# Six plain units at the start of a feed forward, a new order of VectorE's sums, and a third pair of banks

**Trace summary.** How to read it: one execution, slowest core, us unless ns; L and a number is a source line. 1 busy time by engine, 2 the same in 40 slices (tenths; PEclk the granted TensorE clock), 3 DMA queues, 4 the chain that set the end, 5 groups by cost and what they waited for, 6 DMA issues and landing times. The chain is left out here.

```text
span 1932.9 us, 35791 instructions
## 1 busy us (share of the span) xinstructions
PE 1849.7 (96%) x13586; PEld 1549.0 (80%) x13586; DVE 1315.7 (68%) x2221; ACT 719.1 (37%) x1426; POOL 690.5 (36%) x556
## 2 busy tenths in 40 slices
PE   7999999899799999999999999599999999999999
PEld 5997887566587777777777787599999999877776
DVE  5655777777467567656766656988888888654565
ACT  5544444454344444444445122232323223211110
POOL 4663323100145332323234333554554545212211
PEclk9999999899899999999999999799999999999999
DMA  5665222844201243322331312122232222333222
GB/s 186 201 217 155 99 89 78 175 103 103 68 14 23 66 150 93 96 60 62 82 87 52 117 66 66 36 75 88 69 96 70 87 79 69 130 141 141 82 79 103
DMA packets 206116, 186.00 MB, mean 96 GB/s; under 512 B 64393, under 2 KB 179842, under 8 KB 205818
## 3 DMA queue, kind: packets, MB, share of 16 engines
q1 hardware_dynamic: 204762, 182.63, 31.0%
q0 software_dynamic: 144, 1.08, 0.3%
q10 hardware_dynamic: 1040, 0.00, 0.0%
HBM read 139.77 MB, written 43.93 MB: 95 GB/s over the span
## 5 line engine op out<-in xcount | busy, mean ns | idle before, releaser
L2299 POOL TENSOR_TENSOR s_b_latT<-s_b_latT_hi,s_b_latT_lo 128x1024 f32<-128x1024 f32 x64 | 153.8, 2404 | 327.4 <-DVE s_b_latT_lo L2371 327.4
L2398 DVE TENSOR_REDUCE s_b_ssq<-s_b_ksq 128x8 f32<-128x512 f32 x256 | 172.4, 684 | 115.3 <-ACT s_b_ksq L2243 113.4
L2243 ACT ACTIVATE s_b_ksq<-sm_ps 128x512 f32<-128x512 f32 x256 | 152.9, 598 | 204.1 <-PE sm_ps L2491 166.6
L2491 PE MATMUL sm_ps<-s_b_wk_hi,s_b_latT_hi 128*128 128x512 f32 x512 | 206.8, 404 | 5.5 <-ACT s_b_ksq L2243 5.5
L2491 PE MATMUL sm_ps<-s_b_wk_hi,s_b_latT_lo 128*128 128x512 f32 x512 | 200.3, 391 | 0.0
L2491 PE MATMUL sm_ps<-s_b_wk_lo,s_b_latT_hi 128*128 128x512 f32 x512 | 199.7, 390 | 0.0
L3393 DVE TENSOR_TENSOR f_y<-sm_ps,f_y 128x1024 f32<-128x1024 f32 x80 | 97.7, 1224 | 102.8 <-PE sm_ps L3577 102.5
L3577 PE MATMUL sm_ps<-f_wd_hi,f_hid_hi 128*128 128x512 f32 x352 | 140.5, 399 | 3.3 <-DVE f_y L3393 3.3
L3472 PE MATMUL sm_ps<-f_t_hi,f_s_hi 128*128 128x256 f32 (+1 forms) x504 | 142.5, 283 | 0.0
L3472 PE MATMUL sm_ps<-f_t_lo,f_s_hi 128*128 128x256 f32 (+1 forms) x504 | 142.3, 282 | 0.0
L3472 PE MATMUL sm_ps<-f_t_hi,f_s_lo 128*128 128x256 f32 (+1 forms) x504 | 142.1, 282 | 0.0
(11 more groups left out here) (477 smaller groups left out, 5011.9 us busy)
## 6 DMA issues: line engine op xcount, KB each, us to landing
p_latn<-in_cache_kv_latent SPq DMA_DIRECT2D x256, 128.0 KB, 2.0
f_hid_raw<-s_hid SPq DMA_DIRECT2D x11, 1032.0 KB, 5.5
f_wd_raw<-in_w_down SPq DMA_DIRECT2D x11, 1024.0 KB
f_a_raw<-in_w_gate SPq DMA_DIRECT2D x21, 512.0 KB, 4.0
f_a_raw<-in_w_up SPq DMA_DIRECT2D x21, 512.0 KB, 4.9
s_hid<-f_ea SPq DMA_DIRECT2D x42, 128.0 KB, 1.7
t_w_raw<-in_w_in SPq DMA_DIRECT2D x8, 640.0 KB, 6.8
t_seg<-s_acs SPq DMA_DIRECT2D x9, 512.0 KB, 5.0
```

Of the source, the lines that this page charges most:

```text
L2243: out(act.activation(ksq[j % 2][:, :], ps[:, 3 + j % 2, :], ACT.Square, scale=QK ** -0.5), "sq_done")
L2299: out(pool.tensor_tensor(out=flat(latT), in0=flat(latT_hi).bitcast(F32), in1=flat(latT_lo).bitcast(F32), op=ALU.add), "sum_done")
L2398: out(dve.tensor_reduce(ssq[p][:, GP * g + j, :], by_head(ksq[j % 2][:, :], NOPE), AXX, ALU.add), "red_done")
L2491: ins = pe.matmul(ps[:, 3 + j % 2, :], l[g % 2][:, c, j, :], w[:, c, :], start=(c == 0 and l is latT_hi and w is wk_hi), stop=(c == 1 and ...
```

**Old kernel.**

| what | time |
|---|---|
| median of 3 executions | 1929.69 us (1928.2 to 1932.17) |
| the profiled execution's own time | 1934.95 us |
| its span in the trace | 1932.9 us |
| feed forward: first matmul | 1190.4 us |
| seven-product units (42) | 1246.1 to 1663.3 us |
| down products and end | 1663.3 to 1932.9 us |
| TensorE busy, whole span | 1849.7 us (96%) |
| VectorE busy, whole span | 1315.7 us (68%) |

**Computes.**

```python
D_MODEL, SEQ, DEC_BATCH = 1024, 1024, 8
D_FF = 2816
n = rmsnorm(h, ffn_norm_g)
return h + (jax.nn.silu(n @ w_gate) * (n @ w_up)) @ w_down
```

**Modification.** Units are now counted from tile 0 (44 in place of a tile and 42 units). Units 0, 1, 2, 3, 5 and 7 are plain products: four groups of 24 matmuls each (gate and up, left and right block), 96 matmuls where a seven-product unit has 84. Unit 4 is the first that reads the sums of even units, unit 9 the first that reads those of odd units. VectorE's order is new: the samples' normalised rows come before the last two steps of the first sums, the low parts of the activations' sums move from GpSimd to VectorE, and the sums of weights begin with tile 2. The down products use three pairs of banks in turn. Cut to its core:

```diff
-    UNITS = 2 * (KF - 1)
+    UNITS = 2 * KF
+    DIRECT = (0, 1, 2, 3, 5, 7)
+    FIRST = [4, 9]
+    def down_bank(n):
+        return (4, 6, 0)[n % 3]
+    def bank(u, j):
+        return (places.index((u, j)) + 4) % 8
...
     @block.gpsimd
-        low_turned(0, T3, 2)
-        low_turned(0, T1, 1)
-        low_turned(0, T2, 3)
...
-        low_weights(1)
-        low_turned(0, T4, 4)
-        low_turned(1, T3, 2)
-        low_turned(1, T4, 4)
-        for f in range(2, KF):
+        for f in range(1, KF):
             low_weights(f)
...
     @block.vector
+        def products(u):
+            for e, name, tanh, at, n in ((ea, "hid_a", "tanh_a", GL, HC), (eb, "hid_b", "tanh_b", GR, width(u))):
+                e = e[slot(u)][:, 0:n]
+                wait(dve, tanh, u + 1)
+                take(dve.scalar_tensor_tensor(out=e, in0=e, scalar=1.0, in1=ps[:, bank(u, at), 0:n], op0=ADD, op1=ALU.mult))
+                wait(dve, "up_ready", 2 * nth(u) + 1 + at // 2)
+                wait(dve, "taken", taken(u, at))
+                out(dve.scalar_tensor_tensor(out=e, in0=e, scalar=0.5, in1=ps[:, bank(u, at + 1), 0:n], op0=ALU.mult, op1=ALU.mult), name)
...
-        turn_sums(0, (4, 5, 6, 7))
-        weight_sums(1)
-        first_gate(0)
+        turn_sums(0, (4, 5))
         wait(dve, "s_turned", 1)
...
+        turn_sums(0, (6, 7))
+        products(0)
+        for t, n in ((T1, 1), (T3, 2), (T2, 3), (T4, 4)):
+            low_turned(0, t, n)
+        products(1)
+        weight_sums(2)
         wait(dve, "s_by_dve", 4)
         turn_sums(1, (1, 2, 3))
-        first_gate(1)
+        products(2)
         turn_sums(1, (4, 5, 6, 7))
-        low_turned(1, T1, 1)
-        low_turned(1, T2, 3)
-        first_gate(2)
+        products(3)
-        for u in range(UNITS):
-            second_sum(u)
...
+        for u in range(4, UNITS):
+            if direct(u):
+                if not direct(u - 1):
+                    finish_right(u - 1)
+                products(u)
+                for t, n in {5: ((T1, 1), (T3, 2)), 7: ((T2, 3), (T4, 4))}[u]:
+                    low_turned(1, t, n)
+            else:
...
     @block.tensor
-        first_hidden()
-        for u in range(UNITS):
-            p1(u)
...
+        for at in (GL, GR, UL, UR):
+            group(0, at)
+        turn_samples()
+        for at in (GL, UL):
+            group(1, at)
+        wait(pe, "s_by_dve", 4)
+        for at in (GR, UR):
+            group(1, at)
+        for u in range(2, UNITS):
+            if direct(u):
+                for at in (GL, UL, GR, UR):
+                    group(u, at)
+            else:
+                p1(u)
...
         def down(i):
-                n, at = i * NT + t, 4 + 2 * (t % 2)
-                if n == 0:
-                    wait(pe, "taken", taken(UNITS - 1, P7))
-                if n == 1:
-                    wait(pe, "taken", taken(UNITS - 1, P2))
-                after(pe, "added", n - 1)
+                n, at = i * NT + t, down_bank(i * NT + t)
+                if n < 3:
+                    for c in range(2):
+                        last_use(at + c)
+                after(pe, "added", n - 2)
```

More of the change, by code:

```diff
@@ L2988, in ffn_block @@
     P1, P6, P7, P5, P2, P4, P3 = range(7)
+    GL, UL, GR, UR = range(4)
     T_READ = {T1: 4, T3: 5, T2: 6, T4: 7}
@@ L3000, in after, with direct, nth, taken @@
             wait(eng, name, n)
-    def tile_of(u):
-        return 1 + u // 2
+    def direct(u):
+        return u in DIRECT
+    def nth(u):
+        return sum(direct(v) == direct(u) for v in range(u))
+    places = [(u, j) for u in range(UNITS) for j in range(4 if direct(u) else 7)]
+    def bank(u, j):
+        return (places.index((u, j)) + 4) % 8
+    def taken(u, j):
+        before = sum(2 if direct(v) else 6 for v in range(u))
+        return before + ((1 + j // 2) if direct(u) else j)
+    def freed(u, j):
+        if direct(u):
+            return ("taken", taken(u, j)) if j % 2 == 0 else (("hid_a", "hid_b")[j // 2], u + 1)
+        return ("s1_done", nth(u) + 1) if j == P1 else ("taken", taken(u, j))
     def width(u):
@@ L3008, in slot, with rows_free, sums_free, split_before @@
     def slot(u):
[L3009 to L3020, removed]
+        return u % 2
+    def down_bank(n):
+        return (4, 6, 0)[n % 3]
+    def rows_free(f, j):
+        u = 2 * f + 1
+        if direct(u):
+            return ("gate_ready", "up_ready")[j], 2 * nth(u) + 2
+        return ("p2_ready", "p4_ready")[j], nth(u) + 1
+    def sums_free(f):
+        u = 2 * f if direct(2 * f + 1) else 2 * f + 1
+        return "p3_ready", nth(u) + 1
+    def split_before(f):
+        return 0 if f == 1 else 2 + 4 * (f - 2)
     def halves(p):
@@ L3029, in load_weights @@
         def load_weights(f, j):
[L3030 to L3033, removed]
+            if f >= 2:
+                wait(sp, *rows_free(f - 2, j))
             w = a["w_up" if j else "w_gate"]
@@ L3067, in _ @@
         wait(sp, "s_by_dve", 1)
[L3068 to L3073, removed]
+        sp.dma_start(s["hs"], h[0:NS, 0, :]).then_inc(hs_stored, 16)
         for u in range(1, UNITS):
-            f = tile_of(u)
+            f = u // 2
             store_hidden(u - 1)
@@ L3080, in _ @@
             if u == UNITS - 2:
-                wait(sp, "p3_ready", UNITS - 2)
+                wait(sp, *sums_free(KF - 2))
                 load_hidden(0)
@@ L3084, in _ @@
         store_hidden(UNITS - 1)
-        wait(sp, "p3_ready", UNITS)
+        wait(sp, *sums_free(KF - 1))
         load_down(1)
@@ L3103, in _, with low_rows @@
     def _(pool):
[L3104 to L3108, removed]
-        def low_weights(f):
[L3111 to L3123, removed]
+        def low_rows(f, j):
+            q = f % 2
+            if f >= 2:
+                wait(pool, "w_sums", 3 * (f - 1))
+            wait(pool, "w_hi_done", split_before(f) + 1 + j)
+            out(pool.tensor_tensor(out=a_lo[q][:, j, :, :], in0=a_raw[q][:, j, :, :], in1=f32(a_hi[q][:, j, :, :]),
+                                   op=ALU.subtract), "w_lo_done")
+        def low_weights(f):
+            q = f % 2
+            low_rows(f, 0)
+            if f >= 2:
+                for j in range(2):
+                    part = slice(2 * j, 2 * j + 2)
+                    wait(pool, "w_hi_done", split_before(f) + 3 + j)
+                    out(pool.tensor_tensor(out=s_lo[q][:, part, :, :], in0=s_raw[q][:, part, :, :], in1=f32(s_hi[q][:, part, :, :]),
+                                           op=ALU.subtract), "w_lo_done")
+            low_rows(f, 1)
         def low_down(i):
@@ L3129, in low_down @@
                                    op=ALU.subtract), "down_lo_pool")
-            wait(pool, "p4_ready", UNITS - 1)
+            wait(pool, "p4_ready", nth(UNITS - 2) + 1)
             wait(pool, "wd_hi_done", 2 * i + 1)
@@ L3168, in high_weights @@
             q = f % 2
[L3169 to L3172, removed]
             for j in range(2):
+                if f >= 2:
+                    wait(act, *rows_free(f - 2, j))
                 act.wait_ge(w_loaded[j], 16 * f)
                 out(act.activation(a_hi[q][:, j, :, :], a_raw[q][:, j, :, :], ACT.Copy), "w_hi_done")
[L3176 to L3183, removed]
+            if f >= 2:
+                for j in range(2):
+                    part = slice(2 * j, 2 * j + 2)
+                    if f >= 4:
+                        wait(act, *sums_free(f - 2))
+                    wait(act, "w_sums", 3 * (f - 2) + 2 + j)
+                    out(act.activation(s_hi[q][:, part, :, :], s_raw[q][:, part, :, :], ACT.Copy), "w_hi_done")
         def keep_p1(u):
-            wait(act, "p1_ready", u + 1)
-            after(act, "hid_a", u - 1)
+            wait(act, "p1_ready", nth(u) + 1)
+            wait(act, "hid_a", u - 1)
             out(act.activation(s1[slot(u)][:, 0:HC], ps[:, bank(u, P1), 0:HC], ACT.Copy), "s1_done")
@@ L3197, in tanh_left @@
         def tanh_left(u):
-            wait(act, "taken", taken(u, P2))
+            if direct(u):
+                wait(act, "gate_ready", 2 * nth(u) + 1)
+                src = ps[:, bank(u, GL), 0:HC]
+            else:
+                wait(act, "taken", taken(u, P2))
+                src = s1[slot(u)][:, 0:HC]
             stored_before(u)
-            out(act.activation(ea[slot(u)][:, :], s1[slot(u)][:, 0:HC], ACT.Tanh, scale=0.5), "tanh_a")
+            out(act.activation(ea[slot(u)][:, :], src, ACT.Tanh, scale=0.5), "tanh_a")
         def tanh_right(u):
-            wait(act, "taken", taken(u, P3))
+            if direct(u):
+                wait(act, "gate_ready", 2 * nth(u) + 2)
+                src = ps[:, bank(u, GR), 0:width(u)]
+            else:
+                wait(act, "taken", taken(u, P3))
+                src = s2[slot(u)][:, 0:width(u)]
             stored_before(u)
-            out(act.activation(eb[slot(u)][:, 0:width(u)], s2[slot(u)][:, 0:width(u)], ACT.Tanh, scale=0.5), "tanh_b")
```

(183 more changed lines are left out.)

62 lines of the change are left out of this document (21 added, 41 removed).

**Forecast.** VectorE was taken to bound the kernel at the start of the feed forward, TensorE's chain nearly all the rest. 27 us less 7, plus 3, less 2 gave about 21 us of gain: 1908 us, range 1900 to 1918.

**After the run.** The edit saved 0.81% of the run time.

| | before | after |
|---|---|---|
| median of 4 executions | 1930.06 us (1928.2 to 1932.17) | 1914.8 us (1912.05 to 1916.38) |
| ratio to before, 95% interval | | 0.9919 (0.9902 to 0.9936) |
| span of the trace | 1932.9 us | 1911.6 us |
| first matmul of the feed forward | 1190.43 us | 1185.80 us |
| from there to the end of the units' last product | 472.9 us | 456.8 us |

The kernel is 15.3 us faster. The two spans differ by 21.3 us, but 4.6 us of that lies ahead of the feed forward, in code that the change does not touch: in the eight traces of this study the first matmul of the feed forward comes between 1185.8 and 1190.8 us. So the comparison that counts is of the three stretches: 16.7 us.

What follows compares the result with a forecast made beforehand.

Steps and rivals of the forecast that it cites:

- the one forecast: Start of the feed forward: TensorE gets work that needs no sums while VectorE makes them, ending its 10.6 and 10.2 us waits.
- 42 units, 417.19 us, 9.93 us each: Units from 1246 us on, kernel before: said to follow without a wait, 0.118 us per matmul.
- 27 us of gain without waits: Feed forward's units: if TensorE never waited, six plain units and 38 others would end at 1636 instead of 1663.3 us.
- 7 us of waits and lower clock: Start of the feed forward: 7 us taken off the gain, for the gates of units 2 and 3 and the samples.
- 1237 to 1245: Before unit 4: VectorE finishes the gates of units 2 and 3 near these us, about when unit 4 wants their banks.
- at most the 3.3 us: Down products: the most the third pair of banks can return, the time they wait; entered as plus 3 us.
- some 2 us: Start of the down products: loss because the first pair lies in banks of the last unit's last products, which VectorE takes late.
- strongest way to a slower end: VectorE beside GpSimd: some 15 operations at 3.32 us, not 1.23, add 31 us of waits; about 1936 us; slower, chance 0.04.

**Why the prediction was right, and where its terms were off.**

The forecast was 1908 us, within 1900 to 1918, and faster; measured were 1914.8 us.

**The main cause is the one forecast: TensorE no longer stands still while VectorE makes the sums, because plain units, computed without the seven-product scheme, give it work that needs no sums.** In its first 60 us of the feed forward TensorE idled 22.5 us before (10.63 for the samples, 10.15 for sums and gates, 1.74 for a split, the making of a low part) and 3.7 us after (3.53 for a gate and 0.18 for the samples). VectorE did not get faster: from the first matmul to the last gate ahead of the loop of units it took 55.7 us before and 60.4 after, 4.4 of these in waits of its own. The whole account of the stretch to the last unit's product, at the pace of the full clock: before, 42 units at 10.00 us and 144 matmuls of tile 0 at 0.157 us make 442.6 of 472.9 us, and 30.3 are waits and low clock; after, 38 units at 10.00 and 6 at 11.5 make 449.0 of 456.8, and 7.8 are lost. So 22.5 us less are lost, 6.4 more are worked, and 16.1 gained.

**The strongest other reading was VectorE's new order, since the longest wait was for the samples.** With the samples alone moved ahead, and no unit made plain, the kernel before took 1930.08 us against 1930.15: the 10.6 us wait went, and the next one grew from 10.2 to 16.3 us. Of two waits on one busy engine, taking away the first lengthened the second. The other part of the new order, the low parts that went from GpSimd to VectorE, was not tried alone; since VectorE's row as a whole did not get shorter, it is unlikely to have ended the waits by itself, but that is argued and not shown.

**The pace of "42 units, 417.19 us, 9.93 us each", from which the forecast had its 27 us of gain without waits, was misread.** That piece of the chain begins behind the wait, at 1246 us, but four of the first unit's seven products had run ahead of it, from 1230.14 to 1235.98 us in the trace before; its row counts 3,480 matmuls, and 42 units have 3,528. The error was small only because the piece also holds about 2.9 us of low clock behind the wait, against the 5.7 us of the 48 matmuls that it lacks. The pace is 10.00 us: when the changed kernel was given other banks for its down products, 36 units without a wait took 360.00 us. A plain unit takes up to 11.5 us, not the 11.35 of 96 average matmuls. Six plain units and 38 others are 449.0 us of work and not 445.6, so the gain without waits is 23.9 us, not 27.

**The "7 us of waits and lower clock" allowed for the start was right: 7.8.** VectorE finished the gates of units 2 and 3 from 1236 to 1246 us, as forecast for 1237 to 1245, but in that trace the feed forward began 4.6 us sooner, so relative to its start the gates came that much later. The wait was 3.53 us and the low clock behind it 3.0 (unit 4 took 12.94 us, a like unit at the full clock 9.94). ScalarE held the gate of unit 2 too, by doing two high parts ahead of its tanh. With that tanh moved ahead of them, though, 3.4 us of waits remained, at two places. Much of what makes VectorE late there can be read from the trace of the changed kernel: six of its sums for the odd units stand beside GpSimd's splits of tile 2's weights.

```profile
1217.86 4.59 DVE L3294 TENSOR_TENSOR f_t_raw<-nT_hi 128x1024 f32<-128x1024 f32 x2
1222.48 11.18 DVE L3294 TENSOR_TENSOR f_t_raw<-f_t_raw,nT_lo 128x1024 f32<-128x1024 f32 x4
...
1240.43 1.22 DVE L3294 TENSOR_TENSOR f_t_raw<-nT_hi,f_t_raw 128x1024 f32<-128x1024 f32 x1
```

```profile
1217.92 3.41 POOL L3127 TENSOR_TENSOR f_gu_lo<-f_a_raw,f_gu_hi 128x1024 fp32r<-128x1024 f32 x1 [13.84 <-DVE f_s_raw L3341]
1221.29 6.74 POOL L3137 TENSOR_TENSOR f_s_lo<-f_s_raw,f_s_hi 128x1024 fp32r<-128x1024 f32 x2
```

The six took 15.8 us; at the 1.22 us that one takes with GpSimd idle they would take 7.3. The 8.5 us between are an estimate from these rows, and more than the 3.53 us for which TensorE then waited. No run moved these splits.

**The third pair of banks was to return "at most the 3.3 us" of waits in the down products, against "some 2 us" for the late banks: both left out the clock.** The two waits in the down products and the clock behind them cost 4.0 us before (264.3 us against 260.3 with three pairs at the full clock); two pairs put back into the changed kernel cost 2.5. Against that, the handover from the units took 2.9 us instead of 1.0, and in the trace of the changed kernel the clock stood at 0.61 just behind it, 1.6 us more in the first part. The pair that the first down product takes, and the bank of the samples' sums, are those of the last unit's last products, which VectorE reads only after it has split the down weights. With the pairs and the samples moved to banks that are free sooner, the handover took 1.0 us again and the kernel 1911.96 us (the kernel before took 1933.01 beside it). So in these traces the third pair and the shift of the banks just cancelled: 4.0 returned, 3.5 lost. Of the 3.5 the handover is 1.9, as forecast; the 1.6 of low clock came up in one of three traces with the same two waits.

The terms as measured, 23.9 less 7.8, less 3.5, plus 4.0, are 16.6 us; the stretches show 16.7 and the medians 15.3.

**The forecast's strongest way to a slower end did not come about in the changed kernel, but it is real.** It was that some 15 operations more of VectorE would run beside GpSimd's and take three times as long. In the stretch up to the last gate ahead of the loop of units, eight of VectorE's sums were held up in this way before and five after, and four of these five are in the rows above. With four plain units instead of six and the odd units' splits left where GpSimd splits a tile's weights, the four took 11.22 us, TensorE waited 9.7 us for them, and the kernel took 1926.34 us: three quarters of the gain were gone. With the four splits moved to where GpSimd was idle they took 4.76 us and the kernel took 1914.4 us. So six plain units are not needed for the gain; four do it, if the splits stand well.

What stays open: the gap of 3.5 us ahead of unit 4 was not closed. Moving GpSimd's splits of tile 2's weights off VectorE's second sums, or making the gates of units 2 and 3 between the first steps of these sums, would show whether it can be; neither was tried. Nor was the share of the low parts' move measured by itself.

**What to carry to other kernels.**

Where two waits of the fast engine hang on one busy engine, add up the busy engine's whole row before pricing either: removing the first wait alone only lengthened the second here, and work that doesn't need that row is what fills the gap. When pieces of such a kernel are moved, look at what the third engine does at the new place, since a sum of two SBUF tensors on VectorE beside a split on GpSimd cost more than twice its time here (3.3 to 3.45 us for 1.22). And when banks are numbered anew, ask of the next stage's first banks which engine reads them last, and when.

**What the runs showed of the hardware.**

VectorE and GpSimd hold each other up in operations on two SBUF tensors, and not where one of VectorE's two operands lies in PSUM. VectorE's timeline in the changed kernel, and GpSimd's at the same time:

```profile
1252.66 0.42 DVE L3396 SCALAR_TENSOR_TENSOR f_eb<-f_eb,f_s 128x256 f32<-128x256 f32 x1
1253.11 2.50 DVE L3398 SCALAR_TENSOR_TENSOR f_eb<-f_eb,f_c 128x256 f32<-128x256 f32 x1
1255.53 0.41 DVE L3351 SCALAR_TENSOR_TENSOR f_ea<-f_ea,sm_ps 128x256 f32<-128x256 f32 x1
1256.05 0.42 DVE L3354 SCALAR_TENSOR_TENSOR f_ea<-f_ea,sm_ps 128x256 f32<-128x256 f32 x1
```

```profile
1252.82 2.51 POOL L3127 TENSOR_TENSOR f_a_lo<-f_a_raw,f_a_hi 128x1024 fp32r<-128x1024 f32 x1 [21.41 <-DVE f_s_raw L3341]
1255.29 4.94 POOL L3137 TENSOR_TENSOR f_s_lo<-f_s_raw,f_s_hi 128x1024 fp32r<-128x1024 f32 x2
```

The same kind of operation takes 0.42 us ahead of GpSimd's split, 2.50 beside it, until about that split's end, and 0.41 beside the next when one operand (sm_ps) lies in PSUM. In a row of such operations on both engines each also slows the other: four splits of VectorE took 11.22 us where they take 4.62 to 4.76 alone, and GpSimd's took 3.3 us each instead of 2.4. The Trainium skill, in "SBUF — State Buffer", section "Who interferes with whom", says that a VectorE instruction with two SBUF inputs contends with a GpSimd instruction that reads SBUF, for a lock held through the whole instruction, and that one with at most one SBUF input, outside VectorE's two-port modes, does not. These rows agree with it in both halves.

Two SBUF inputs are not the only case, as the samples' rows in the same trace show:

```profile
1199.62 2.17 DVE L3432 TENSOR_SCALAR nT_hi<-f_nv_s 128x64 fp32r<-128x64 f32 x1
```

```profile
1199.34 4.74 POOL L3127 TENSOR_TENSOR f_a_lo<-f_a_raw,f_a_hi 128x1024 fp32r<-128x1024 f32 x2
```

This operation reads one SBUF tensor of 64 columns, and took 2.17 us, until 0.05 us past the end of the first of the two splits; in the trace before it took 1.61 us and ended 0.05 us past a split as well. The traces don't show in which mode it ran.

The granted clock does not follow the waits closely. The changed kernel, two pairs of banks and the tanh moved all had the same two waits at the handover (1.2 and 0.6 us), but the first part of the down products took 24.01 us in the first of these traces and 22.45 and 22.43 in the others; only the first showed 0.61 there. A single trace's low clock behind a short wait is not yet a property of the kernel.
